# A two-layer transformer trunk on one core: engines and order of the small steps in the second attention layer

**Profiler page.** How to read it: one execution, slowest core, us unless ns; L and a number is a source line. 1 busy time by engine, 2 the same in 40 slices (tenths; PEclk the granted TensorE clock), 3 DMA queues, 4 the chain that set the end, 5 groups by cost and what they waited for, 6 DMA issues and landing times.

```text
span 1465.2 us, 18479 instructions
## 1 busy us (share of the span) xinstructions
PE 1419.6 (97%) x6669; PEld 1167.9 (80%) x6669; DVE 1155.9 (79%) x1036; ACT 942.4 (64%) x818; POOL 76.9 (5%) x100
## 2 busy tenths in 40 slices
PE   7999999999988999999999999999999999999996
PEld 6867888887776877888888888888888888888874
DVE  5565555567776698888888988889888888898896
ACT  5655434334464567777777777777777777777773
POOL 0300000000043100000000000000000000001000
PEclk9999999999989999999999999999999999999999
DMA  9603665554416579999999999999999999999992
GB/s 335 228 1 115 231 199 189 184 181 154 157 55 235 180 268 358 369 382 383 375 365 409 359 355 420 370 364 391 377 363 388 377 378 369 401 360 398 418 354 89
DMA packets 126717, 435.39 MB, mean 297 GB/s; under 512 B 9008, under 2 KB 13520, under 8 KB 112336
## 3 DMA queue, kind: packets, MB, share of 16 engines
q1 hardware_dynamic: 119216, 419.33, 76.7%
q0 software_dynamic: 3200, 11.54, 2.0%
q10 hardware_dynamic: 4256, 3.92, 0.8%
HBM read 426.89 MB, written 7.87 MB: 297 GB/s over the span
## 4 chain that ended last, share of the span: by engine, by line
PE 84%; issue 8%; DVE 4%; ACT 1%; DMA 1%; POOL 1%; DVEq 0%; POOLq 0%; SPq 0%; ACTq 0%
PE ps L1593 76%; PE ps L1607 2%; PE ps L2029 1%; DVE wlo L996 1%; DVE wlo L1494 1%; PE ps L1769 1%; DMA raw<-w_in_even 1%; PE ps L1623 1%; ACT whi L502 0%; DMA outputs<-y_f 0%; PE ps L1736 0%; POOL share L974 0%; PE ps L1761 0%; PE ps L2036 0%; PE ps L1798 0%
## 5 line engine op out<-in xcount | busy, mean ns | idle before, releaser
L1494 DVE TENSOR_TENSOR wlo<-raw,whi 128x2048 fp32r<-128x2048 f32 x330 | 750.8, 2290 | 108.7 <-ACT whi L781 107.7
L781 ACT ACTIVATE whi<-raw 128x2048 fp32r<-128x2048 f32 x330 | 630.5, 1918 | 205.1 <-PE ps L1593 203.6
L1593 PE MATMUL ps<-whi,xghi 128*128 128x512 f32 x896 | 354.4, 396 | 4.7 <-DVE wlo L1494 4.2
L1593 PE MATMUL ps<-whi,xglo 128*128 128x512 f32 x896 | 349.4, 390 | 0.0
L1593 PE MATMUL ps<-wlo,xghi 128*128 128x512 f32 x896 | 349.1, 390 | 0.0
L1593 PEld LDWEIGHTS ps<-whi,xghi 128*128 128x128 f32 x896 | 168.3, 188 | 45.7 <-DVE wlo L1494 11.6
L1593 PEld LDWEIGHTS ps<-whi,xglo 128*128 128x128 f32 x896 | 168.2, 188 | 35.8
L1593 PEld LDWEIGHTS ps<-wlo,xghi 128*128 128x128 f32 x896 | 168.4, 188 | 33.2
L1593 PE MATMUL ps<-whi,hehi 128*128 128x512 f32 x448 | 175.9, 393 | 1.7 <-DVE wlo L1494 1.6
L1593 PE MATMUL ps<-whi,helo 128*128 128x512 f32 x448 | 174.5, 389 | 0.0
L1593 PE MATMUL ps<-wlo,hehi 128*128 128x512 f32 x448 | 174.3, 389 | 0.0
(11 more groups left out here) (294 smaller groups left out, 1188.9 us busy)
## 6 DMA issues: line engine op xcount, KB each, us to landing
raw<-w_gu_moe SPq DMA_DIRECT2D x221, 1024.0 KB, 7.3
raw<-w_down_moe SPq DMA_DIRECT2D x112, 1024.0 KB, 7.2
raw<-w_gu_dense SPq DMA_DIRECT2D x22, 1024.0 KB, 5.1
raw<-w_in_odd SPq DMA_DIRECT2D x12, 1024.0 KB, 5.1
raw<-w_down_dense SPq DMA_DIRECT2D x11, 1024.0 KB, 5.0
raw<-w_in_even SPq DMA_DIRECT2D x6, 1024.0 KB, 14.6
raw<-w_out_even SPq DMA_DIRECT2D x4, 1024.0 KB, 9.0
raw<-w_out_odd SPq DMA_DIRECT2D x4, 1024.0 KB, 5.8
```

The costliest lines, as they stand in the source:

```text
L781: nc.scalar.activation(whi[n % SPLIT][:, :], src[:, :], ACT.Copy).then_inc(s_hi, 1)
L1494: dve.tensor_tensor(wlo[n % SPLIT][:, :], src[:, :], whi[n % SPLIT][:, :].bitcast(F), ALU.subtract).then_inc(s_lo, 1)
L1593: last = pe.matmul(out, left[l], right[r], start=start and i == 0, stop=stop and i == 2)
```

**Timings so far.**

- median of 3 runs: 1467.08 us (1463.59 to 1468.41)
- profiled execution, its own time: 1466.93 us
- its span: 1465.2 us
- PE busy: 1419.6 us (97%)
- DVE busy: 1155.9 us (79%)
- ACT busy: 942.4 us (64%)
- POOL busy: 76.9 us (5%)
- DMA: 435.39 MB, mean 297 GB/s
- mean granted clock: 0.992
- chain that ended last: PE 84%, issue 8%, DVE 4%, ACT 1%, DMA 1%, POOL 1%

**Computes.**

```python
# layer 1 of 2 (differential attention, 8 heads of width 128), S = 256 tokens, D = 1024, all float32
def diff_attention(q, k, v, cos, sin, lam_q1, lam_k1, lam_q2, lam_k2, subln_g, lambda_init):
    q1, q2 = jnp.split(q, 2, axis=-1); k1, k2 = jnp.split(k, 2, axis=-1)
    q1, q2 = apply_rope(q1, cos, sin), apply_rope(q2, cos, sin)
    k1, k2 = apply_rope(k1, cos, sin), apply_rope(k2, cos, sin)
    lam = (jnp.exp(jnp.sum(lam_q1 * lam_k1)) - jnp.exp(jnp.sum(lam_q2 * lam_k2)) + lambda_init)
    p1 = masked_softmax((q1 @ k1.T) * 64 ** -0.5, chunk_causal_mask)      # per head
    p2 = masked_softmax((q2 @ k2.T) * 64 ** -0.5, chunk_causal_mask)
    o = (p1 - lam * p2) @ v
    return rms_norm(o, subln_g) * (1.0 - lambda_init)

qkv = rms_norm(h, mix_norm_g[1]) @ w_in_odd
h = h + from_heads(diff_attention(...)) @ w_out_odd
h = h + moe_swiglu(rms_norm(h, ffn_norm_g[1]), w_router, w_gu_moe, w_down_moe)   # top 2 of 8 experts
out = rms_norm(h, final_norm_g)
```

**Change tried.**

- **Scores of the first unit** are made inside the second half of the value columns, between its two token tiles, and no longer behind them. The waits for the split q and k move with them (`kC` group 0 there, the others behind).
- **Maxima**: both maps of a unit in one reduction per token tile, two reductions for four.
- **Difference**: p1/d1 - lam p2/d2 becomes (p1 - (lam d1/d2) p2) / d1. The ratio is a small operation on 128 x 2; the pass that scaled the second map is gone; the factor 1/d1 goes into the copy of the head's output.
- **Output copy** is on ScalarE, two operations with that factor. The **squares** go to VectorE.
- **Norm of heads 6 and 7** is on VectorE, one operation per token tile; GpSimd still makes their reciprocal roots.
- **TensorE, units**: four added matmuls of 128 x 512 on the identity ahead of unit 0's transposes, two ahead of those of units 3 to 7.
- **Output projection**: heads 6 and 7 are transposed earlier, and blocks 4 to 7 run as all of the first column half, then all of the second, each with its own release of the split buffer. Tile `T_MOE + 1` is subtracted between the two residual adds.

```diff
--- before.py
+++ after.py
@@ -260,7 +260,7 @@
         s_rot, s_sqc, s_sub = sem("rotated_c"), sem("head_squares"), sem("heads_normed")
         s_prn = sem("probs_over_sum")
         c_t, c_hi, c_lo = sem("headT_full"), sem("headT_hi"), sem("headT_lo")
-        out1_full = sem("out1_first_half_full")
+        s_sub_last = sem("last_heads_normed")
         s_res = sem("residual_added")
         f_act, f_h, f_t, f_hhi, f_ht, f_d, f_add = [sem(n) for n in (
             "ffn_silu", "ffn_hidden", "ffn_hidT_full", "ffn_hidT_hi", "ffn_hidT_ready", "ffn_down_full", "ffn_down_added")]
@@ -718,27 +718,23 @@
                     act.wait_ge(s_used, T_IN1 + 12)
                     for t in range(TT):
                         copy_out(("in1", 5, t), vC[:, t, CH:2 * CH], scale=scale_of(MIX1, t))
+                if i < C_HEADS:
+                    act.wait_ge(s_of, u + 1)
                 if 3 <= i < C_HEADS:
-                    act.wait_ge(s_of, u + 1)
                     nc.scalar.activation(xhi[:, i - 3, :], headT_bank(i - 3), ACT.Copy).then_inc(c_hi, 1)
+                if i < C_HEADS:
+                    act.wait_ge(s_diff, i + 1)
+                    for t in range(TT):
+                        last = nc.scalar.activation(xn[:, t, i * C_DV:(i + 1) * C_DV], ps[:, OUT_BANK, t * C_DV:(t + 1) * C_DV],
+                                                    ACT.Copy, scale=rden[:, u, t:t + 1])
+                    last.then_inc(s_mix, 1)
                 if i == 1:
                     upto(T_OUT1 + 1)
-                if i:
-                    hd = i - 1
-                    act.wait_ge(s_mix, u)
-                    if hd:
-                        act.wait_ge(s_sqc, hd)
-                    for t in range(TT):
-                        col = SUBLN + C_HEADS * t + hd
-                        last = nc.scalar.activation(junk[:, t, :], xn[:, t, hd * C_DV:(hd + 1) * C_DV], ACT.Square,
-                                                    accum_out=ssq[:, col:col + 1])
-                    last.then_inc(s_sqc, 1)
             upto(T_OUT1 + 2)
             for hd in range(C_HEADS - 3, C_HEADS):
                 act.wait_ge(c_t, hd - (C_HEADS - 3) + 1)
                 nc.scalar.activation(xhi[:, hd, :], headT_bank(hd), ACT.Copy).then_inc(c_hi, 1)
-                if hd == C_HEADS - 3:
-                    upto(T_OUT1 + 3)
+            upto(T_OUT1 + 3)
 
             act.dma_start(gain[0][:], a["ffn_norm_g"][1:2, :].to_broadcast([P, D])).then_inc(s_gain[0], 16)
             act.dma_start(gain[1][:], a["final_norm_g"].rearrange("(a n) -> a n", a=1).to_broadcast([P, D])).then_inc(s_gain[1], 16)
@@ -936,6 +932,8 @@
                                        ALU.mult).then_inc(s_tab, 1)
             for hd in range(C_HEADS):
                 rsqrt(5 + hd, SUBLN + hd, TT, C_HEADS)
+                if hd >= C_HEADS - 2:
+                    continue
                 pool.wait_ge(s_rstd, RSTD[MIX1] + 1 + hd)
                 for t in range(TT):
                     head = xn[:, t, hd * C_DV:(hd + 1) * C_DV]
@@ -1127,10 +1125,9 @@
                                                       in1=bias[:, u, n - 1::-1], scale=1.0, scalar=LOWEST,
                                                       op0=ALU.add, op1=ALU.max, accum_out=mx[:, u, t:t + 1]))
                 maps = 1 if u < UNITS0 else 2
-                for m in range(maps if u >= A_HEADS else 0):
+                if u >= A_HEADS:
                     for t, (c0, c1) in enumerate(((0, 128), (128, 384))):
-                        col = 2 * m + t
-                        step(dve.reduce_max(mx[:, u, col:col + 1], ps[:, 2 * (u % 2) + m, c0:c1], AX.X))
+                        step(dve.reduce_max(mx[:, u, t:t + 2 * maps - 1:2], ps[:, 2 * (u % 2):2 * (u % 2) + maps, c0:c1], AX.X))
                 settle()
                 scale = 1.0 if u < A_HEADS else B_SCALE if u < UNITS0 else C_SCALE
                 dve.tensor_scalar(nmx[:, u, 0:2 * maps], mx[:, u, 0:2 * maps], -scale, None, ALU.mult).then_inc(s_nm, 1)
@@ -1273,7 +1270,7 @@
             dve.wait_ge(s_lam, 2)
             step(dve.tensor_tensor(lam[:, 4:5], lam[:, 2:3], lam[:, 3:4], ALU.subtract))
             settle()
-            step(dve.tensor_scalar(lam[:, 5:6], lam[:, 4:5], LAMBDA_INIT, None, ALU.add))
+            step(dve.tensor_scalar(lam[:, 5:6], lam[:, 4:5], LAMBDA_INIT, -1.0, ALU.add, ALU.mult))
             settle()
             upto(T_IN1 + 10)
             heads_lo("kC", kC, 4, 8)
@@ -1286,13 +1283,11 @@
                 settle()
                 if u >= UNITS0 + 2:
                     dve.wait_ge(s_ptf, u - 1)
-                for t, (c0, c1) in enumerate(((0, 128), (128, 384))):
-                    step(dve.tensor_scalar(scaled2[:, c0:c1], probs1[u % 2][:, 1, c0:c1], rden[:, u, 2 + t:3 + t],
-                                           lam[:, 5:6], ALU.mult, ALU.mult))
+                step(dve.scalar_tensor_tensor(mx[:, u, 2:4], den[:, u, 0:2], lam[:, 5:6], rden[:, u, 2:4], ALU.mult, ALU.mult))
                 settle()
                 for t, (c0, c1) in enumerate(((0, 128), (128, 384))):
-                    last = dve.scalar_tensor_tensor(diff[u % 2][:, c0:c1], probs1[u % 2][:, 0, c0:c1], rden[:, u, t:t + 1],
-                                                    scaled2[:, c0:c1], ALU.mult, ALU.subtract)
+                    last = dve.scalar_tensor_tensor(diff[u % 2][:, c0:c1], probs1[u % 2][:, 1, c0:c1], mx[:, u, 2 + t:3 + t],
+                                                    probs1[u % 2][:, 0, c0:c1], ALU.mult, ALU.add)
                 last.then_inc(s_diff, 1)
                 dve.wait_ge(s_diff, u - UNITS0 + 1)
 
@@ -1310,28 +1305,36 @@
                     upto(T_OUT1 + 1)
                 if u < UNITS:
                     if i >= 3:
-                        dve.wait_ge(c_hi, i - 2)
-                    dve.wait_ge(s_of, u + 1)
-                    dve.tensor_copy(xn[:, :, i * C_DV:(i + 1) * C_DV],
-                                    ps[:, OUT_BANK, 0:2 * C_DV].rearrange("p (t d) -> p t d", t=TT)).then_inc(s_mix, 1)
-                    if i >= 3:
+                        dve.wait_ge(s_mix, u + 1)
                         dve.tensor_tensor(xlo[:, i - 3, :], headT_bank(i - 3), xhi[:, i - 3, :].bitcast(F),
                                           ALU.subtract).then_inc(c_lo, 1)
                 if 0 <= i - 1 < C_HEADS:
-                    dve.wait_ge(s_sqc, i)
+                    dve.wait_ge(s_mix, u)
+                    for t in range(TT):
+                        col = SUBLN + C_HEADS * t + i - 1
+                        part = xn[:, t, (i - 1) * C_DV:i * C_DV]
+                        step(dve.tensor_tensor_reduce(out=junk[:, t, :], in0=part, in1=part, scale=1.0, scalar=0.0,
+                                                      op0=ALU.mult, op1=ALU.add, accum_out=ssq[:, col:col + 1]))
+                    settle()
                     mean(SUBLN + i - 1, TT, C_DV, C_HEADS).then_inc(s_ms, 1)
-            upto(T_OUT1 + 2)
+            for hd in (C_HEADS - 2, C_HEADS - 1):
+                dve.wait_ge(s_rstd, RSTD[MIX1] + 1 + hd)
+                for t in range(TT):
+                    head = xn[:, t, hd * C_DV:(hd + 1) * C_DV]
+                    col = SUBLN + C_HEADS * t + hd
+                    last = dve.scalar_tensor_tensor(head, head, rstd[:, col:col + 1], g_sub, ALU.mult, ALU.mult)
+                last.then_inc(s_sub_last, 1)
             for hd in range(C_HEADS - 3, C_HEADS):
                 dve.wait_ge(c_hi, hd + 1)
                 dve.tensor_tensor(xlo[:, hd, :], headT_bank(hd), xhi[:, hd, :].bitcast(F), ALU.subtract).then_inc(c_lo, 1)
                 if hd == C_HEADS - 3:
-                    upto(T_OUT1 + 3)
+                    upto(T_OUT1 + 2)
             upto(T_MOE)
-            dve.wait_ge(out1_full, 1)
+            dve.wait_ge(s_used, T_OUT1 + 3)
             add_columns("out1", 0)
+            upto(T_MOE + 1)
             dve.wait_ge(s_used, T_OUT1 + 4)
             add_columns("out1", 1)
-            upto(T_MOE + 1)
             left_lo(5)
             rstd_of(FFN1)
 
@@ -1743,7 +1746,10 @@
 
             def headT(hd):
 
-                pe.wait_ge(s_sub, hd + 1)
+                if hd < C_HEADS - 2:
+                    pe.wait_ge(s_sub, hd + 1)
+                else:
+                    pe.wait_ge(s_sub_last, hd - (C_HEADS - 2) + 1)
                 for t in range(TT):
                     last = pe.transpose(headT_bank(hd)[:, t * P:(t + 1) * P], xn[:, t, hd * C_DV:(hd + 1) * C_DV], ident)
                 return last
@@ -1859,13 +1865,29 @@
                 for g in range(4):
                     transposes((name, g), [rotated[:, t, k * P:(k + 1) * P] for k in (2 * g, 2 * g + 1) for t in range(TT)])
 
-            def between_v0():
-                heads_transposed("kC", 2)
-
-            for c in range(5):
-                columns("in1", c, T_IN1 + 2 * c, left=None if c else halves(3), between=between_v0 if c == 4 else None)
+            def block_of(key, n, kb, width=CH):
```

(52 more changed lines are left out.)

**Outcome.** Change in run time: -0.3%.

| | before | after |
|---|---|---|
| median | 1466.86 us (12 runs, 1462.10 to 1470.33) | 1462.67 us (12 runs, 1459.05 to 1466.20) |
| ratio, 95% interval | | 0.997 [0.996, 0.998] |
| profiled execution, its span | 1466.93, 1465.2 us | 1460.35, 1458.6 us |
| mean granted clock of the profiled execution | 0.992 | 0.996 |
| PE, DVE, ACT, POOL busy | 1419.6, 1155.9, 942.4, 76.9 us | 1416.1, 1151.4, 941.5, 66.3 us |

The change is faster by 4.2 us. The profiled execution gained more, 6.6 us; it is 2.3 us faster than the median of its kernel. In the twelve runs of the changed kernel the time goes with the mean granted clock (TensorE's clock as the chip allowed it, as a share of full speed), from 1459.05 us at 0.998 to 1466.20 us at 0.992. So the two traces are compared by stretch, and medians are used beside them.

What follows compares the result with a forecast made beforehand. The prediction took TensorE to bound the kernel, counting where it stands still or runs slowly between 384 and 472 us. Terms 3.0 + 3.9 + 3.1 - 1.3 = 8.7 us faster gave 1458.4 us, range 1453.5 to 1463.5.

Steps and rivals of the forecast that it cites:

- The wait for the last head: Output projection: TensorE's 2.74 us wait for GpSimd's norm goes, with perhaps 1.2 us of reduced clock; 3.9 us gained.
- The release by column halves: Behind the projection: rounding and subtraction of tile T_MOE + 1 fall inside the second column half; 3.0 us gained.
- The units: Attention units: about 0.5 us less VectorE work per unit shortens waits; with the clock's part, 3.1 us gained.
- The clock: Attention units: added matmuls may hold up TensorE's clock, 0.63 and 0.58 in two stretches; part of the 3.1 us.
- The scores inside the value columns: Value columns: early scores delay the columns' end, and with it copy, rounding and subtraction before VectorE's first maxima; 1.3 us lost.
- The rival: Clock falls over the projection, added matmuls and delayed columns lengthen units beyond the tail's gain; about 1472 us, slower 0.04.
- the two terms behind the units together: Projection and way to the router: 3.0 us from separate column-half release and 3.9 us from the last head's wait.

**Why the prediction held in direction, and where its sum went wrong.**

The forecast was 1458.4 us, 8.7 us faster; measured were 1462.67 us, 4.2 us faster, with a ratio of 0.997 [0.996, 0.998]. The direction came out, and so did three of the four terms of the sum. The fourth, for the attention units, failed, and the sum with it.

**Main cause of the gain: what lies behind the units.** With the norm of the last two heads on VectorE, the new order of the projection and the release by column halves put alone on the kernel before, it took 1460.45 us (0.9954 [0.9941, 0.9967]), 6.8 us less than before and no more than with the whole change. The two intervals overlap at their ends, so it is open whether the parts in the units cost the 2.2 us between the medians or less, or even gave up to 1 us; no gain from them shows.

**The wait for the last head, forecast 3.9 us (2.74 of waiting, 1.2 of reduced clock): right, 0.7 us too small.** From the last value product to the projection's end the kernel took 22.8 us before and 18.2 after, 4.6 us less. TensorE's wait of 2.74 us for head 7 is gone (0.62 us for head 6 is new), and the clock from 452 to 460 us is 1.00 in place of 0.83, by an estimate 1.4 us (0.17 of 8 us). With the norm back on GpSimd and nothing else altered it took 24.1 us there and 1469.76 us in all, which is slower than before: TensorE then stood 4.11 us for head 6. GpSimd has a root, two multiplies and a gain to do in a row, and its two multiplies took 3.22 us beside VectorE's subtraction of a weight tile, and 1.2 us without it. In the kernel before it was head 7's root and multiplies that met such subtractions, 2.77 and 2.91 us against 0.72 and 1.19 for head 6. Two fused VectorE operations per head, four in 1.27 us, took their place. The Trainium skill, page "SBUF — State Buffer", section "Who interferes with whom", says that a VectorE instruction with two SBUF inputs contends with a GpSimd instruction that reads SBUF; these rows agree: the subtraction has two SBUF inputs, and the multiplies of 3.22 us ended 0.5 us behind it.

**The release by column halves, forecast 3.0 us: right in mechanism, and 0.8 us too large.** The way from the projection's end to the first expert product went from 27.1 to 24.9 us, and back to 27.3 us with one release at the end. That run took 1463.99 us, 1.3 us more than the changed kernel, with intervals that overlap, so the 2.3 us are shown by the traces and not by the medians. The forecast counted 1.93 us of rounding and 2.29 us of subtraction less 1.3 us of residual add, which is 2.9, and up to the router's first product 2.7 us came (2.53 us in place of 5.26). What it left out lies behind: TensorE, earlier now, waits 0.51 us for the copied logits and 0.71 us for VectorE's choice of experts, and from the router's first product to that choice takes 13.62 us in place of 13.05.

**The units, forecast 3.1 us: this step failed.** With the 1.3 us counted as lost for the early scores the forecast was 1.8 us for this stretch. From the transposes of k, ahead of the units, to the last value product the traces show 55.2 us before and 55.0 after, 0.2 us. VectorE's own work did fall as forecast (the scaling pass of 0.67 us gave way to a ratio of 0.22). The forecast counted that and not what ScalarE's program order would do. Moving the output copy to ScalarE put the wait for head 1's value product ahead of the rounding of tile `T_OUT1 + 1`, a weight tile of the output projection; the rounding began at 413.44 us in place of 410.65. Behind it on ScalarE the copy of head 2's transposed difference came late, and TensorE waited 1.60 us for it; VectorE stood 3.22 us for the tile, and TensorE waited 0.63 us for the next difference. With that rounding put ahead of the wait, and nothing else altered, the stretch took 51.6 us and the kernel 1458.57 us (0.9942 [0.9926, 0.9957]), 4.1 us less. Of the 3.4 us that the stretch got shorter, 2.4 lie behind the moved rounding and are its cost; the other 1.0 is a fall of the clock at 404 us, ahead of it, that the one trace has and the other has not. That the rest of the 4.1 us is the clock too fits the runs, whose clock lies higher, and is not shown run by run.

With the tile back in its place the parts in the units are worth about what was forecast: 1.9 us against the kernel with only the parts behind the units (1458.57 and 1460.45 us; forecast 1.8 with the early scores), and 3.5 us with the scores put back too (1456.96 us; forecast 3.1). The intervals of the first pair overlap; in the second pair all six runs lie below all five.

**The clock, part of the same 3.1 us: the added matmuls seem to help, and were not enough.** With them left out the median was 1.7 us longer (1464.40 us, intervals that overlap a little) and the twelve runs lay at a clock of 0.987 to 0.994 in place of 0.992 to 0.998; in its trace the clock was 0.57 in the window at 404 us and 0.66 and 0.50 in those at 420 and 424 us. With them the clock at 420 us was 1.00 in the changed kernel's trace and 0.50 in the trace of the kernel with one release, whose units have the same code; from the value product of head 0 on the units took 31.3 and 34.7 us. With VectorE's wait of 3.22 us shortened to 0.86, six runs lie at 0.995 to 0.998. The traces show 7.0 us as won and the medians 4.2. Of these 2.8 us, 2.3 are that the traced execution of the changed kernel, at a clock of 0.996, is faster than its kernel's median; which of the runs without a trace lost its clock where is not shown. The Trainium skill, page "TensorE: Matmul & The Clock Gate", section "What's actually happening", has two levels of the clock, 1.2 and 2.4 GHz. The traces agree: the windows at 0.50 and 1.00 are these, and in a window between them both occur (behind 404 us at 0.69, a matmul of 128 x 512 took 0.63 us at first and 0.39 later).

**The scores inside the value columns, forecast as a loss of 1.3 us: right.** With the tile rounded early, moving the scores back behind the columns made every later point 1.3 us earlier and the kernel 1456.96 us in place of 1458.57. They take 1.3 us of TensorE ahead of the end of the columns, on which ScalarE's copy and rounding and then VectorE's first maxima wait; nothing needs them before those are done.

**The rival, slower at about 1472 us, did not come.** Its first half was seen (the clock still fell in the units, the columns were delayed), its second, a fall over the projection, only where GpSimd kept the norm.

**Where luck helped.** The forecast for the two terms behind the units together, 6.9 us, is close to the 6.8 that they gave in the traces and alone in the medians, because one was 0.7 us too small and the other 0.8 too large. The failed term alone would have left the total about 1.6 us short; most of the rest of the gap of 4.5 us (2.3 us) is that the median run is slower than the traced one, at a lower clock, for which the forecast had no term.

**What to carry to other kernels.**

When an operation moves to another engine, list what stands behind it in that engine's program: a new wait there holds up everything that follows, and here one weight tile behind it cost 2.4 us of path and 4.1 us in the medians, nearly the whole net gain. Work that only feeds the next stage (weight tiles) belongs ahead of a wait for this stage's result. Judge such a change by stretches of the trace between fixed points, and the medians beside them, since with the granted clock the twelve runs of one kernel spread over 7 us. Before a difference between two traces is put down to an edit, look whether it lies behind the edit: here 1.0 us of 3.4 did not.

**What the runs showed of the hardware that was not expected.**

- GpSimd's operations stretch beside VectorE's subtraction of a tile of 128 x 2048 with two SBUF inputs: two multiplies 3.22 against 1.20 us, and a root of 128 x 2 elements 2.77 against 0.72. The subtraction took 2.28 us beside the former and 2.72 beside the latter.
- The same sequence of units ran at a clock of 1.00 or of 0.50 over the same matmuls in two traces, for 3.4 us of difference from the value product of head 0 on (31.29 and 34.69 us).
- Equal waits did not give equal clocks: TensorE waited the same 1.62 us ahead of the same scores at 401 us in the changed kernel and in the two runs that altered only the norm or only the release; the window from 404 to 408 us then ran at 0.69 in the first and at 1.00 in the other two, a difference of 1.0 us.
